# Reordering TensorE's work in the token mixer: sums of squares joined, spreads moved ahead of a product, token turns interleaved by head

### Which function is being tuned?

```python
def l2norm(x):
    return x * lax.rsqrt(jnp.sum(x * x, axis=-1, keepdims=True) + EPS)

def gdn_mixer(qkv, z, a_gate, b_gate, conv_w, a_log, dt_bias, gdn_norm_g):
    qkv = jax.nn.silu(causal_depthwise_conv(qkv, conv_w)).astype(f32)
    q, k, v = jnp.split(qkv, 3, axis=-1)
    ...
    q = l2norm(heads(q)) * (GDN_HEAD_DIM ** -0.5)
    k = l2norm(heads(k))
    v = heads(v)
    ...
    o = gated_delta_rule(q, k, v, g, beta).transpose(0, 2, 1, 3)
    ...

def gated_delta_rule(q, k, v, g, beta):
    ...
    kkt = jnp.einsum('bhncd,bhnsd->bhncs', k_beta, k) * decay
    a_mat = jnp.where(strict, kkt, 0.0) + jnp.eye(CHUNK, dtype=q.dtype)
    sol = lax.linalg.triangular_solve(a_mat, rhs, left_side=True, lower=True,
                                      unit_diagonal=True)
    ...
```

### What was edited?

In TensorE's program three things are put in another order. The sums of squares 4 to 7 go ahead of p4(3), behind sums 0 to 3. The spreads 0 to 3 go ahead of p2(4), where they stood behind it. In turn_tokens, the transpose of a head is followed by that head's two products, where all transposes stood ahead of all products. No instruction is added or left out, and the other engines' programs stay as they are.

```diff
--- before.py
+++ after.py
@@ -1506,11 +1506,10 @@
                         pe.wait_ge(vk_ev, 6 * t)
                     pe.wait_ge(sil, 12)
                     for h in range(NH):
-                        pe.transpose(ps[:, 3, h * P:(h + 1) * P], m.qkv[:, 8 + h, t * P:(t + 1) * P], m.ident[:])
-                    for h in range(NH):
+                        n = slice(h * P, (h + 1) * P)
+                        pe.transpose(ps[:, 3, n], m.qkv[:, 8 + h, t * P:(t + 1) * P], m.ident[:])
                         for a in range(2):
-                            last = pe.matmul(ps[half[a], 7, h * P:(h + 1) * P], both[:, h, t, 192 * a:192 * a + CH], m.ident[:],
-                                             start=True, stop=True)
+                            last = pe.matmul(ps[half[a], 7, n], both[:, h, t, 192 * a:192 * a + CH], m.ident[:], start=True, stop=True)
                     last.then_inc(vk, 1)
 
                 def values(t):
@@ -1780,15 +1779,13 @@
                 turn_back(3)
                 p3(3)
                 p7(3)
-                for n in range(4):
+                for n in range(8):
                     add_squares(n)
                 p4(3)
-                for n in range(4, 8):
-                    add_squares(n)
                 p1(4)
-                p2(4)
                 for n in range(4):
                     spread(n)
+                p2(4)
                 p5(4)
                 for n in range(4, 8):
                     spread(n)
```

### What did one profiled run look like?

The page is one execution under the profiler, slowest core; times in us unless marked ns, Lnnn a source line. Parts: engine busy times, 40 slices in busy tenths (PEclk is TensorE's granted clock), DMA queues, the critical chain, the costliest instruction groups (busy, mean ns, idle before and its releaser), DMA issues. The chain is left out here.

```text
span 1339.6 us, 20902 instructions
## 1 busy us (share of the span) xinstructions
PE 1274.9 (95%) x8436; PEld 744.7 (56%) x8436; DVE 651.2 (49%) x1325; ACT 338.3 (25%) x578; POOL 272.4 (20%) x376
## 2 busy tenths in 40 slices
PE   7999999989998987989999999999999999999997
PEld 3555678855445332333488888888864633333332
DVE  7739758626666321212579995143544622111007
ACT  5423342524012100101345563111001211111113
POOL 4100530001000110110147537905300001010000
PEclk8999999999999998989999999999999999999999
DMA  9910011176648999999933111312135679999994
GB/s 371 378 64 1 1 63 65 52 295 223 235 189 287 412 425 421 424 425 423 401 134 119 63 63 63 126 63 79 63 141 236 250 288 367 420 391 424 389 414 188
DMA packets 43826, 316.00 MB, mean 236 GB/s; under 512 B 7256, under 2 KB 7264, under 8 KB 25040
## 3 DMA queue, kind: packets, MB, share of 16 engines
q1 hardware_dynamic: 35688, 296.34, 55.3%
q0 software_dynamic: 7584, 17.23, 3.4%
q10 hardware_dynamic: 456, 1.08, 0.2%
HBM read 302.11 MB, written 22.56 MB: 242 GB/s over the span
## 5 line engine op out<-in xcount | busy, mean ns | idle before, releaser
L2484 PE MATMUL m_ps<-store,par 128*32 128x512 f32 (+2 forms) x896 | 148.6, 594 | 0.0
L2484 PE MATMUL mix_ps<-store,par 128*32 128x512 f32 (+2 forms) x608 | 120.4, 622 | 18.3 <-issue 8.9
L2372 POOL DMA_INDIRECT y_t<-x_rows,m_token x25 | 25.5, 1019 | 451.1 <-DVE m_token L2358 195.3
L3200 PE MATMUL mix_ps<-y_t,store 128*128 128x256 f32 x432 | 96.2, 379 | 0.0
L2628 DVE TENSOR_TENSOR m2r_a<-m2r_a,m_ps 128x256 f32<-128x256 f32 x22 | 9.3, 422 | 170.7 <-ACT m2r_a L2549 170.7
L2484 PEld LDWEIGHTS m_ps<-store,par 128*32 128x32 f32 (+2 forms) x896 | 46.0, 119 | 81.2 <-issue 81.2
L3200 PEld LDWEIGHTS mix_ps<-y_t,store 128*128 128x128 f32 x432 | 82.1, 190 | 13.7 <-issue 2.6
L1284 PE MATMUL mix_ps<-y_t,store 128*128 128x512 f32 x192 | 85.6, 598 | 0.0
L2484 PEld LDWEIGHTS mix_ps<-store,par 128*32 128x32 f32 (+2 forms) x608 | 37.9, 127 | 79.8 <-issue 79.6
L2506 PE MATMUL m_ps<-store,m2r_a 128*32 128x512 f32 (+2 forms) x448 | 76.3, 595 | 0.2
L2506 PE MATMUL mix_ps<-store,m1r_a 128*32 128x512 f32 (+2 forms) x304 | 60.0, 608 | 7.1 <-issue 6.5
(11 more groups left out here) (848 smaller groups left out, 2410.2 us busy)
## 6 DMA issues: line engine op xcount, KB each, us to landing
store<-in_gu SPq DMA_DIRECT2D x51, 2048.0 KB, 15.7
store<-in_dn SPq DMA_DIRECT2D x51, 1024.0 KB, 18.4
store<-in_w_in SPq DMA_DIRECT2D x14, 2048.0 KB, 11.0
store<-in_w_ada SPq DMA_DIRECT2D x12, 2048.0 KB, 10.1
mods<-in_gu SPq DMA_DIRECT2D x8, 2048.0 KB, 16.5
store<-in_w_out SPq DMA_DIRECT2D x4, 2048.0 KB, 8.5
mods<-in_dn SPq DMA_DIRECT2D x8, 1024.0 KB, 20.8
store<-y_rows SPq DMA_DIRECT2D x8, 1024.0 KB, 10.1
```

Of the source, the lines that this page charges most:

```text
L2372: pool.indirect_dma_start(to, None, c.x_rows, bass.IndirectOffsetOnAxis(c.token[:, i:i + 1], 0), bounds_check=T - 1, oob_is_err=False).the ...
L2484: last = pe.matmul(ps[who, 2 + j % 2, :], xt[:, k, who], w[:, k, :], start=(k == 0), stop=(k == KD - 1))
L3200: last = pe.matmul(pz[:, bank, half_t[p]], left(p)[:, k, :], right[:, k, :], start=(k == 0), stop=(k == 3))
```

### How long did it take before?

| what | value |
|---|---|
| time, median of 3 | 1341.95 us (1341.36 to 1343.09) |
| the profiled execution's own time | 1341.36 us |
| its span in the profile | 1339.6 us |
| TensorE (PE) busy | 1274.9 us, 95% |
| weight loads of TensorE (PEld) | 744.7 us, 56% |
| VectorE (DVE) busy | 651.2 us, 49% |
| ScalarE (ACT) busy | 338.3 us, 25% |
| DMA over the span | 242 GB/s |

### What did the forecast say?

TensorE was taken to set the pace, busy 29.98 to 30.00 of 30 us. Squares about +1.7 us and token turns 2.9 us gave +4.6, cut to +4.1 us for later waits: 1346.0 us, range 1342.6 to 1348.6 us.

### What happened to the run time?

Slower: a run takes 0.53% more time than it did.

| what | before | after |
|---|---|---|
| median time | 1342.67 us (1341.36 to 1344.83) | 1349.88 us (1347.44 to 1352.20) |
| the profiled execution's own time | 1341.36 us | 1349.52 us |
| its span | 1339.6 us | 1347.8 us |
| TensorE busy | 1274.9 us | 1282.2 us |
| mean granted clock of the profiled execution | 0.987 | 0.984 |

The ratio is 1.0053, 95% interval 1.0039 to 1.0067: the change makes the kernel 7.1 us slower (5.2 to 9.0 us). The medians are of six executions each; the three of the table before are among the six of the kernel before.

A forecast was written before the change was run, and what follows sets the result against it.

The forecast's parts named there:

- The direction: Whole kernel: slower by over 0.2% with chance 0.68, within 0.2% 0.27, faster by over 0.2% 0.05.
- the price of the way back in the token turns: Interleaved token turns: going back from 64-wide products to transposes, three times per turn, put at 0.07 us each.
- the part that later waits were to swallow: Behind the changed stretch: later waits may absorb a small part of the delay, cutting +4.6 us to +4.1 us.
- the start: Whole kernel before the change: 1341.95 us from three executions, the time to which the forecast slowdown was added.
- Sums of squares joined: Squares: TensorE idles about 2 us for ScalarE, p1(4) starts 2.1 us later; about +1.7 us after a smaller score(0) wait.
- The lengths gain nothing from earlier sums: Spreads: VectorE is still in a convolution when the sums are there, so earlier sums bring no gain.
- Token turns: Four token turns: three more shape changes each way per turn, 3 x 0.24 = 0.7 us per turn, 2.9 us in all.
- both terms of the sum: Squares about +1.7 us and token turns 2.9 us, both slower, together +4.6 us.

### Why was the prediction wrong in its size and right in its two main causes?

The main cause of the slowdown is TensorE's own time in the stretch between the sums of squares and the values, which grew from 80.38 to 85.82 us, by 5.44 us: 1.8 us because four sums of squares wait for ScalarE, and 3.6 us because interleaved token turns make TensorE change its array shape more often. With each part alone the stretch grew by 1.82 and by 3.59 us, which adds up to 5.41. TensorE has almost no idle time there that could take the delay in: from 184 to 264.3 us of the kernel before it was busy for 79.56 of 80.30 us, at full clock. The first measurement gave 7.1 us for the whole kernel; the rest of it, 1.7 us, is not shown to belong to the change.

The forecast was 1346.0 us (1342.6 to 1348.6), slower with a chance of 0.68, from 1341.95 us. Measured were 1349.88 us. The direction held, the size and the range did not. Three steps failed: the price of the way back in the token turns (0.07 us put, 0.15 us measured), the part that later waits were to swallow (0.5 us put, nothing measured), and the start, 1341.95 us from three executions with nothing put for the spread between executions. The first two alone do not lead out of the range: 1341.95 + 5.4 is 1347.4 us. The start does: 40 later executions of the kernel before (29 on one chip, 11 on another) had a mean of 1343.9 us, 2.0 us higher, and 1343.9 + 5.4 is 1349.3 us.

- **Sums of squares joined: +1.7 us forecast, +1.8 us measured.** Held. The forecast said that p4(3) used to fill ScalarE's time for the second four squares, and that TensorE would now idle. The profile after shows the wait by name: the second group of sums takes 2.61 us instead of 1.06, its idle time ended by ScalarE's squares, at their pace of 0.52 us. With the sums joined and nothing else, the first product behind the chunk products (score(0)) started 24.21 us behind the first sum, exactly as in the full change, against 22.28 us before.
- **The lengths gain nothing from earlier sums.** Held. VectorE took up the sums at 190.78 us in the profile after and at 190.59 us before, since a convolution occupies it until then. The first four spreads, moved ahead of a product, started at 195.56 us instead of 196.71, as soon as the root was there, but VectorE took up what they give at 198.42 us against 198.23 before, so this changed nothing.
- **Token turns: +2.9 us forecast, +3.6 us measured.** The mechanism held, one price in it did not. The passage from the transposes to the 64-column products was read from the trace at 0.17 us of idle weight load. The way back has no row of its own in the kernel before, and 0.07 us was put for it. It costs as much as the way there: one head takes 0.63 us in the changed kernel, of which the transpose takes 0.11 us and the four instructions of the products 0.22 us where the shape does not change. That leaves 0.30 us for a round trip and not 0.24. From start to start the way there costs 0.15 us (237.71 to 237.97, less 0.11) and the way back 0.15 us (237.97 to 238.34, less 0.22). Three more round trips in each of four turns are 12 x 0.30 = 3.6 us. The kernel before had a row that speaks against 0.07 us: the passage from the 64-column products to the 64x64 products of the solve step showed 0.17 us of idle weight load, as the way there did. Idle time of weight loads alone can also miss such a cost: between the solve step and the first transpose of a turn their rows leave 0.07 us, yet the next start comes 0.65 us after that of the last 16 loads, where it comes after 0.47 us behind a like group that no change of shape follows.
- **It is the shape, not the alternation.** With the turns interleaved just so, but the values turned by pairs of 64-column products, so that one shape holds through the turn, the weight loads had no idle time inside it and the turn took 1.90 us instead of 2.51, with more products. The Trainium skill, page "TensorEngine Tiling (Array Packing)", section "Key Properties", says that a change of tiling mode, unlike a change of tile, drains the engine. The trace agrees, with 0.17 us of idle weight load at passages between 128 and 64 columns and none between the products of one shape, which go from one half of the rows to the other. The mode of a transpose has no share that the traces show: elsewhere in the kernel before, four transposes took 0.44 us to the start of a 128-column product, where the four of a token turn took 0.58 us to the start of a 64-column one.
- **"A small part may be swallowed by later waits", 4.6 us cut to 4.1 us.** This step failed. Nothing was swallowed: behind the stretch, TensorE waits for weights that a DMA brings (rows before and after):

```profile
270.79 3.22 PE L1690 MATMUL mix_ps<-store,mods 128*32 128x512 f32 x16 [4.38 <-DMA store<-in_w_ada]
```

```profile
276.53 3.64 PE L1689 MATMUL mix_ps<-store,mods 128*32 128x512 f32 x16 [4.48 <-DMA store<-in_w_ada]
```

The wait is as long as before, as the load was also issued later, at 267.73 us instead of 262.09. Compared at equal granted clock (against a straight line through the times and clocks of 40 executions of the kernel before) the change costs 5.4 +- 0.7 us, all that the stretch lost.
- **The rest of the distance.** The first measurement gave 7.1 us, 1.7 us more than the stretch lost. Run again beside the kernel before, the same change was 5.5 us slower (3.6 to 7.4), at a mean granted clock of 0.9847 against 0.9845. The 40 executions of the kernel before cover 1339.6 to 1348.6 us, 0.93 us for each 0.001 of clock. So no lower clock was found that the change draws (0.9842 over all its 15 executions, 0.9839 over the 40), nor one in a kernel that was held up for 6.0 us with added products (0.9834 against 0.9837). The first six executions of the kernel before had a mean of 1342.8 us, 1.2 us under the 1343.9 us of the 40. That they got a higher clock by chance fits this, but only the profiled one of them has a clock on record (0.987), so the cause stays open. The forecast range, 6 us wide, took no account of this spread, and with the start taken from three executions between 1341.36 and 1343.09 us it sat too low. That the direction came out does not hang on it: both terms of the sum have the sign that was forecast.

### What carries over to other kernels?

On an engine that is never idle, count the changes of array shape before its instructions are put in another order: here each round trip between 128-column and 64-column work cost 0.30 us, and grouping by shape avoided it; making all of one shape avoided it too, though the added products left a turn 0.29 us longer than the grouped one (1.90 against 1.61 us). Read such a cost from start to start, not from idle time alone. Work that stands between two steps of another engine's loop (here half a chunk product between two groups of sums) hides that engine's time, and an engine that runs its program in order pays when it is moved behind them. For a difference below half a per cent, compare the stretch itself in both traces and set the times against each execution's granted clock; the plain comparison showed 0.5 us where the stretch had lost 1.8 us, and 7.1 us where it had lost 5.4 us.

### What did the runs show of the hardware that was not expected?

The mean granted clock of one and the same kernel on one core went from 0.980 to 0.988 between executions, and its time with it, from 1348.6 to 1339.6 us. A turn of a 128x128 tile of float32 by a pair of 64-column products with the identity takes 0.22 us (four instructions) and a transpose 0.11 us, but among 64-column products the transpose costs 0.30 us more for the passages to it and from it, and the pair is the cheaper way. Transposes among 128-column products cost no passage (0.44 us for four).
